# Entries of the first two expert tiles made on chip instead of read back from the table

### What is the reference?

```python
def hier_moe(h, w_grp, w_exp, we_gate, we_up, we_down):
    grp_logits = (hf @ w_grp)                      # 4 groups
    g_idx = jnp.argmax(grp_logits, axis=-1)
    in_grp = exp_logits[group g_idx]               # 8 experts of that group
    top_v, top_i = lax.top_k(in_grp, 2)
    weights = softmax(top_v) * p_grp
    # every token goes to two of 32 experts:
    # y = (silu(x @ we_gate[e]) * (x @ we_up[e])) @ we_down[e], times its weight, added up
...
x = x + mixed                                      # mixed = (...) @ w_o
x = x + hier_moe(rmsnorm(x, norm_ffn), w_grp, w_exp, we_gate, we_up, we_down)
y = rmsnorm(x, norm_final)
```

### Which lines change?

The entries of expert tiles 0 and 1 are no longer read back. An input `first_rows` holds, in every partition, the 256 table slots that these two tiles show. In `place`, VectorE compares each token's slot with all 256 (a 0/1 matrix per tile and choice, `hot`); TensorE multiplies each such matrix by the four values of the token's entry (`first_entries`, once per batch), and `keep_entries` adds the three batches and writes `moe_ent` for two tiles. GpSimd's gathers of these tiles follow its last scatters and wait for that alone. `weigh` of a batch is moved from behind `keep_logits` to the front of `place`. Some semaphores are merged.

```diff
+FIRST_ROWS = np.zeros((P, 2 * P), np.float32)
+for _t, _at, _n, _x, _row in ENTRIES:
+    if _t < 2:
+        FIRST_ROWS[:, _t * P + _at:_t * P + _at + _n] = _x * NT + _row + np.arange(_n)
+NOWHERE, MADE_AT = 4096, 288
...
+        first_rows = sb("first_rows", [P, 2 * P])
+        values, nowhere = sb("ent_values", [P, NTT, 2, 4]), sb("ent_nowhere", [P, 4])
+        first_sum = sb("first_ent_sum", [P, 2, 4])
+        hot = spare[:, 0:2 * D].rearrange("p (j t n) -> p j t n", j=2, t=4)
...
+            sp.dma_start(first_rows[:], a["first_rows"]).then_inc(w_early, 16)
...
-                sp.dma_start(by_group[at:at + n, 0, i, :], table[row:row + n, x4, 0]).then_inc(ent_loaded[i], 16)
+                if i == 2:
+                    sp.dma_start(by_group[at:at + n, 0, i, :], table[row:row + n, x4, 0]).then_inc(ent_third, 16)
...
-                sp.dma_start(by_group[at:at + n, 1:, i, :], table[row:row + n, x4, 1:]).then_inc(ent_loaded[3], 16)
+                sp.dma_start(by_group[at:at + n, 1:, i, :], table[row:row + n, x4, 1:]).then_inc(ent_later, 16)
...
+            pool.wait_ge(first_ent, 1)
             for t in range(2):
-                pool.wait_ge(ent_loaded[t], 32)
                 gather_rows(pool, x[:, t], ent[:, t, 0:1], gathered[t])
-            pool.wait_ge(ent_loaded[2], 32)
-            pool.wait_ge(ent_loaded[3], 16 * 6)
+            pool.wait_ge(ent_third, 32)
+            pool.wait_ge(ent_later, 16 * len(ENTRIES))
...
+            def first_entries(i):
+
+                t0, t1 = BATCHES[i]
+                pe.wait_ge(picked, 2 * i + 2)
+                for u in range(2):
+                    at = rp[:, MADE_AT + 4 * (2 * i + u):MADE_AT + 4 * (2 * i + u) + 4]
+                    if i == 0:
+                        pe.matmul(at, e.ones[:, 0:P], nowhere[:], start=True, stop=False)
+                    for t in range(t0, t1):
+                        for j in range(2):
+                            mm = pe.matmul(at, hot[:, j, t - t0, u * P:(u + 1) * P], values[:, t, j],
+                                           start=(i > 0 and t == t0 and j == 0), stop=(t == t1 - 1 and j == 1))
+                mm.then_inc(ent_made, 1)
...
                         rank(i)
+                    if t == min(t1 + 2, NTT - 1) and t1 < NTT:
+                        first_entries(i)
             rank(len(BATCHES) - 1)
+            first_entries(len(BATCHES) - 1)
...
+            pe.wait_ge(w_early, 32 * EARLY + 16)
...
+                if t == 0:
+                    act_e.wait_ge(first_ent, 2)
                 act_e.activation(act_g[:, t % 2], gu[t % 2][:, 0:DE], ACT.Silu, scale=scale(t)).then_inc(silu, 1)
...
+                st.done(dve.tensor_scalar(values[:, :, j, 0], e.c("token"), 1.0, -float(NOWHERE), ALU.mult, ALU.add))
+                st.done(dve.tensor_scalar(values[:, :, j, 1], s[:, 13 + j], 1.0, -float(NOWHERE), ALU.mult, ALU.add))
+            st.done(dve.memset(nowhere[:, 0:2], NOWHERE / P))
+            st.done(dve.memset(nowhere[:, 2:4], 0.0))
...
-                    st.done(dve.tensor_copy(rent[:, b, j, 2].bitcast(F32), s[:, 9 + j, b]))
-                    st.done(dve.tensor_copy(rent[:, b, j, 3].bitcast(F32), stat[:, 2, b]))
+                    st.done(dve.tensor_copy(values[:, b, j, 2], s[:, 9 + j, b]))
+                    st.done(dve.tensor_copy(values[:, b, j, 3], stat[:, 2, b]))
...
+                if i == 0:
+                    dve.wait_ge(w_early, 32 * EARLY + 16)
+                else:
+                    dve.wait_ge(ent_made, i)
...
-                    do(dve.tensor_copy(slot[:, b, j], s[:, 11 + j, b]))
+                    dve.tensor_tensor(hot[:, j, 0:t1 - t0], first_rows[:].unsqueeze(1).to_broadcast([P, t1 - t0, 2 * P]),
+                                      s[:, 11 + j, b].unsqueeze(2).to_broadcast([P, t1 - t0, 2 * P]),
+                                      ALU.is_equal).then_inc(picked, 1)
+                    st.done(dve.tensor_copy(slot[:, b, j], s[:, 11 + j, b]))
+                    st.done(dve.tensor_copy(rent[:, b, j, 2:4].bitcast(F32), values[:, b, j, 2:4]))
                 st.settle(dve)
                 dve.sem_inc(ent_ready, 1)
+
+            def keep_entries():
+
+                dve.wait_ge(ent_made, len(BATCHES))
+                parts = rp[:, MADE_AT:MADE_AT + 8 * len(BATCHES)].rearrange("p (i x) -> p x i", i=len(BATCHES))
+                do(dve.reduce_sum(first_sum[:].rearrange("p u k -> p (u k)"), parts, X))
+                dve.tensor_copy(ent[:, 0:2, 0:2], first_sum[:, :, 0:2]).then_inc(first_ent, 1)
+                dve.tensor_copy(ent[:, 0:2, 2:4].bitcast(F32), first_sum[:, :, 2:4]).then_inc(first_ent, 1)
...
+                        weigh(i)
                         place(i)
...
-                    if t == t1:
-                        weigh(i)
...
             weigh(end)
             place(end)
+            keep_entries()
             sort_tokens()
...
+                if t == 0:
+                    dve.wait_ge(first_ent, 2)
...
+    a["first_rows"] = FIRST_ROWS
```

More of the change, by code:

```diff
@@ L2190, in stage_experts @@
     ent_ready, entered, w_early, x_zero = sem("ent_ready"), sem("entered"), sem("moe_w_early"), sem("moe_x_zero")
+    picked, ent_made, first_ent = sem("rows_picked"), sem("first_ent_made"), sem("first_ent")
     first_made, first_kept = sem("wo_first_made"), [sem(f"wo_first_kept{c}") for c in range(2)]
-    ent_loaded = [sem(f"ent_loaded{b}") for b in range(4)]
+    ent_third, ent_later = sem("ent_third_loaded"), sem("ent_later_loaded")
     gu_loaded, wd_loaded = ([sem(f"{n}_loaded{b}") for b in range(NW)] for n in ("gu", "wd"))
@@ L2198, in stage_experts @@
     made_y, y_ready = sem("moe_made_y"), sem("moe_y_ready")
-    count_set, order_ready, ordered, fent_loaded, gain_loaded = (sem("count_set"), sem("order_ready"), sem("ordered"),
-                                                                 sem("fent_loaded"), sem("gain_loaded"))
+    count_set, order_ready, ordered, final_loaded = (sem("count_set"), sem("order_ready"), sem("ordered"),
+                                                     sem("final_loaded"))
     f_loaded, f_stored = ([sem(f"f_{n}{b}") for b in range(N_BUFFERS)] for n in ("loaded", "stored"))
@@ L2374, in _ @@
                     sp.dma_start(fent[0:HALF_ROWS, 0:N_EARLY], e.order_d[0:early].rearrange("(i p) k -> p i k", p=HALF_ROWS)
-                                 ).then_inc(fent_loaded, 16)
-                    sp.dma_start(fent[:, N_EARLY:], e.order_d[early:].rearrange("(i p) k -> p i k", p=P)).then_inc(fent_loaded, 16)
+                                 ).then_inc(final_loaded, 16)
+                    sp.dma_start(fent[:, N_EARLY:], e.order_d[early:].rearrange("(i p) k -> p i k", p=P)).then_inc(final_loaded, 16)
                     sp.wait_ge(x1_stored, 16 * NTT)
-                    sp.dma_start(gain, a["norm_final"].to_broadcast([P, D])).then_inc(gain_loaded, 16)
+                    sp.dma_start(gain, a["norm_final"].to_broadcast([P, D])).then_inc(final_loaded, 16)
                 sp.wait_ge(made_gu, t + 3)
@@ L2433, in _ @@
                 if t == TILES - 3:
-                    pool.wait_ge(fent_loaded, 32)
-                    pool.wait_ge(gain_loaded, 16)
+                    pool.wait_ge(final_loaded, 48)
                     results_in(TILES * (GR - 1) // GR)
@@ L2586, in _ @@
             turn(0)
-            pe.wait_ge(w_early, 32 * EARLY)
+            pe.wait_ge(w_early, 32 * EARLY + 16)
             for t in range(TILES):
```

### Where does the old version spend its time?

The page is one execution under the profiler, slowest core; times in us unless marked ns, Lnnn a source line. Parts: engine busy times, 40 slices in busy tenths (PEclk is TensorE's granted clock), DMA queues, the critical chain, the costliest instruction groups (busy, mean ns, idle before and its releaser), DMA issues. The chain is left out here.

```text
span 1700.5 us, 29271 instructions
## 1 busy us (share of the span) xinstructions
PE 1562.1 (92%) x12215; PEld 911.1 (54%) x12215; DVE 612.4 (36%) x1304; ACT 363.5 (21%) x711; POOL 339.6 (20%) x401
## 2 busy tenths in 40 slices
PE   7999987988999999999999999999999389999992
PEld 4664454544687888766767775444455223333320
DVE  4203133433226665552642332344132512222225
ACT  3002143434223333112121111111111211111113
POOL 3001144554110000024242220000001231111123
PEclk9999998999999999999999999999999689999996
DMA  6603487996723220343232114622700559999997
GB/s 224 236 21 112 133 287 279 316 342 220 261 75 107 79 87 26 85 112 93 68 84 60 57 42 154 241 70 78 295 25 38 180 185 403 393 404 405 398 353 247
DMA packets 104437, 309.24 MB, mean 182 GB/s; under 512 B 29272, under 2 KB 39704, under 8 KB 93776
## 3 DMA queue, kind: packets, MB, share of 16 engines
q1 hardware_dynamic: 76928, 232.80, 37.6%
q0 software_dynamic: 26080, 70.26, 13.1%
q10 hardware_dynamic: 1296, 4.29, 0.7%
HBM read 259.02 MB, written 56.14 MB: 185 GB/s over the span
## 5 line engine op out<-in xcount | busy, mean ns | idle before, releaser
L1178 PE MATMUL rw_pp<-rows,rw_w 128*128 128x264 f32 x960 | 218.3, 388 | 0.0
L1495 PE MATMUL gate_p<-rows,gate_w 128*128 128x352 f32 x672 | 206.4, 463 | 0.2 <-DMA gate_w<-in_w_in 0.2
L1178 PEld LDWEIGHTS rw_pp<-rows,rw_w 128*128 128x128 f32 x960 | 182.1, 191 | 33.7 <-issue 2.8
L1495 PEld LDWEIGHTS gate_p<-rows,gate_w 128*128 128x128 f32 x672 | 125.4, 190 | 72.1 <-ACT u_rw L1645 5.2
L2289 PE MATMUL x_p<-wgu,rows 128*32 128x512 f32 (+1 forms) x640 | 126.2, 613 | 7.8 <-issue 5.1
L2289 PE MATMUL x_p<-late,rows 128*32 128x512 f32 (+1 forms) x640 | 125.0, 603 | 2.1 <-ACT rows L2307 2.1
L2488 PE MATMUL x_p<-late 128*128 128x512 f32 x256 | 113.1, 595 | 0.0
L1460 POOL DMA_DIRECT2D t_ring<-t_blocks x128 | 69.3, 549 | 139.3 <-DVE tt L1714 136.6
L2307 ACT ACTIVATE rows<-h_p,vec 128x128 f32<-128x128 f32 x96 | 27.4, 367 | 254.2 <-PE h_p L2284 227.5
L458 POOL DMA_INDIRECT rows<-in_cache_kT,page_index x41 | 41.9, 1021 | 196.6 <-PE fox_b L514 102.4
L934 DVE CUSTOM_DVE_ANT_0 fox_work<-fox_a,fox_work 128x1024 f32<-128x1024 f32 (+7 forms) x64 | 47.0, 754 | 83.5 <-PE fox_a L614 40.2
(11 more groups left out here) (452 smaller groups left out, 2407.8 us busy)
## 6 DMA issues: line engine op xcount, KB each, us to landing
wgu<-in_we_gu SPq DMA_DIRECT2D x16, 2048.0 KB, 20.5
late<-in_we_gu SPq DMA_DIRECT2D x16, 2048.0 KB
wd<-in_we_down SPq DMA_DIRECT2D x16, 1024.0 KB, 22.3
late<-in_we_down SPq DMA_DIRECT2D x16, 1024.0 KB
rows<-in_cache_kT SPq DMA_DIRECT2D x41, 256.0 KB
gate_rows<-u_rw SPq DMA_DIRECT2D x54, 176.0 KB, 1.9
y<-const SPq DMA_DIRECT2D x9, 1024.0 KB, 6.4
rows<-in_cache_v SPq DMA_DIRECT2D x34, 256.0 KB
```

The source lines that it names most:

```text
L1178: mm = pe.matmul(pp[u % 2][:, c, 0:QN], w[:, n % 2, k, :] if n else e.w_first[:, k, :], e.xnT[:, k, at:at + QN], start=(i == 0), stop=(i = ...
L1495: mm = pe.matmul(out[:, 0:GATE_N], gw[:, j % 2, k, :], e.xnT[:, k, at], start=(k == 0), stop=(k == KD - 1))
```

### How long did it take before?

| | |
|---|---|
| time, median of 3 runs | 1707.39 us (1704.3 to 1713.82) |
| profiled execution | 1702.27 us, span 1700.5 us |
| TensorE busy | 1562.1 us, 92% of the span |
| VectorE, ScalarE, GpSimd busy | 612.4, 363.5, 339.6 us |
| TensorE busy in 1320 to 1360 us | 14.24 us of 40, granted clock 0.63 |
| TensorE busy in 1380 to 1440 us | 60.00 us of 60, granted clock 0.99 |
| DMA share in 1440 to 1600 us | 0.99, 399 GB/s |

### Faster or slower?

Change in run time: +0.35%.

Over 22 runs of each kernel, the changed one took 1715.39 us (median, 1705.02 to 1727.26) against 1708.76 us before. The ratio is 1.0035, 95% interval 1.0019 to 1.005: 6.0 us slower, between 3.2 and 8.5 us. Single executions of one kernel differ by more than that, so the two profiled executions (spans 1700.5 and 1714.1 us) must be compared inside the last stage. The first x1 product of 128 rows starts at 1192.48 us before and at 1199.55 us after: 7.07 us of the difference lie ahead of the comparisons, products and gathers that were changed.

The account below looks back on a forecast made before the run. TensorE was taken as gapless until the last x1 tile, then a VectorE, GpSimd and DMA chain set the first expert tile's start, then TensorE again. Sum: -3.7 + 1.7 + 2.0 + 1.9 = +1.9 us; forecast 1709 us, range 1702 to 1715.

Parts of the forecast that it names:

- The likeliest case: Whole kernel: 1709 us, a net +1.9 us; chance 0.80 of staying within 0.5% of before.
- the first batch's products: On busy TensorE: 18 narrow products cost about 1.9 us, at 0.11 us each, estimated from 144 logits matmuls.
- VectorE's two terms: Middle batch's comparing, copying and moved `weigh` keep last logits 2.0 us later; last batch's `place` delays its scatters 1.7 us.
- the gather: Fetch of rows for the first expert tile, after the last scatters: its own 4.88 us stays unchanged.
- it might all fit into VectorE's free time: Before the last logits: moved `weigh` and comparisons fit VectorE's free time, so 2.0 us goes away; no separate chance given.
- TensorE might run the narrow products at no cost: First batch's products run in shadow, removing another 1.9 us; with VectorE's 2.0 also gone, 1705 us; no separate chance given.
- The removed readback of the table: Between last scatter and first gather: 5.0 us becomes the 1.29 us scatter spacing, so the gather starts 3.7 us sooner.
- The two other batches' products and the sum of the entries: Behind the last comparisons: the last batch's products and the sum end while scatters are still being issued, costing nothing.
- a shift of the start is a shift of the end: In the expert tiles: TensorE is full again, so any shift of the first tile's start reaches the end whole.

### Why was the prediction right in its direction and wrong in a term?

**The outcome.** A small loss was forecast, +1.9 us and within 0.5%, and a small loss came: ratio 1.0035, 6.0 us (3.2 to 8.5). The forecast was 1709 us with a range of 1702 to 1715; the ratio put on the 1707.39 us of before is 1713.4 us, near the upper end, and the median of all 22 runs, whose own before was 1708.76 us, is 1715.39 us, just past it. The likeliest case was too low by some 4 us. That the ratio puts it inside the range is owed to its width and to smaller misses that went the other way: one term, the first batch's products, was 7.1 us too low, and against that VectorE's two terms were 0.9 us too high, the gather took 0.5 us less, and 1.1 us came back behind the first expert product.

**The main cause: a run of 18 narrow products on a busy TensorE, priced at 1.9 us, cost 9.0.** In the changed kernel, for the first batch of tokens, TensorE multiplies 16 matrices of zeros and ones by four columns, and twice an all-ones matrix by four, in the middle of its gapless x1 products. They were priced at 0.11 us each, from the logits products. The first fault was the count: the profile records a float32 product twice, the 144 records of logits were 72 products, and 18 products are 36 records. Spread one by one between wide products they cost 3.86 us. The second fault was that the pace was taken as given: with the 18 products one behind the other, the granted clock fell from 1.00 to 0.50 while they were going on, and TensorE was never idle. They took 6.52 us, and the next sixteen records of x1 products, half of whose time was at half clock, 9.43 us instead of 6.95. Together 3.86 + (6.52 - 3.86) + (9.43 - 6.95) = 9.0 us. With these 18 products moved to a time when TensorE is idle (and the middle batch's to another idle time), and the rest of the change kept, the way from the first x1 product to the first expert product fell from 175.85 to 167.14 us (168.29 before the change); with 18 such products on constants as the only addition to the kernel before, it rose to 175.48 us and the kernel was 0.5% slower (ratio 1.0049, 1.0018 to 1.008). With the 18 products spread one by one between wide ones, the clock stayed at 1.00 and the way took 170.99 us.

Two places of the Trainium skill bear on this, both on its page "TensorE: Matmul & The Clock Gate". Its section "LDWEIGHTS (loading the stationary operand)" gives the time of a weight load by the 128 columns of the weights, 107 ns by its formula. The trace agrees at full clock (16 records of logits in 1.71 us, 107 ns each); at half clock a record took 213 ns (3.41 us for 16). Its section "What's actually happening" has the clock set by how busy the array has been, with 1.2 GHz as the level of an idle one. The trace has those two levels, but by its records TensorE was busy without a gap when the clock fell: what it did before was sixteen records of logits and the first of the products of four columns. The same page's table "Why this matters for your kernels" asks that there be no long idle gaps between matmuls, and ahead of this fall there was none: here the measurement decides.

**VectorE's longer chain, priced at +2.0 and +1.7 us, was nearly right.** The comparisons of slots, and `weigh` behind the normalization, were to hold up VectorE. In the middle batch, `weigh` and the comparisons kept the last logits back by 1.61 us, and in the last batch the comparisons kept the scatters back by 1.22 us. A comparison of 768 elements took 0.96 us, as read off the additions of 512 and 1024. The idea that it might all fit into VectorE's free time fell: the last logits waited for VectorE. So did the idea that TensorE might run the narrow products at no cost: it had no idle time there.

**The removed readback of the table, priced at -3.7 us, was right.** The gather of tile 0 is issued 1.29 us after the last scatter instead of 5.00, which is 3.72 us earlier against the scatters. The two other batches' products and the sum of the entries end while scatters are still going out, as was said: the entries are in place at 1365.7 us and the gather goes out at 1367.76. That the gather itself would stay at 4.88 us was a little off: 4.35 us.

**The sum with the measured terms** is 9.0 + 1.6 + 1.2 - 3.7 - 0.5 = +7.6 us up to the first expert product, and at the last down product +6.5 us, 480.65 against 474.13. The missing 1.1 us came back in the expert tiles. There the prediction had TensorE full, so that a shift of the start is a shift of the end. That holds only roughly: TensorE waits for experts' weights for 1.3 us before and 0.5 us after the change, which can make 0.8 of the 1.1 us, and with the first batch's products in idle time for 2.5 us, so that the 1.15 us gained there up to the first expert product were gone at the last down product (474.86 us against 474.13). One execution of each is all there is, so that smaller differences in the expert tiles mean little.

### What carries over to other kernels?

Before work is put on an engine that is full, look for its idle time in the same stage: the same 18 products cost 9.0 us among the x1 products and, 20 us later, where TensorE waited for VectorE, nothing up to the first expert product. A product of 4 columns costs as much as one of 36 (107 ns a record at full clock for both), and a run of them can lower the clock for the wide products behind it; if they can't be moved, spread them between wide ones (3.9 us instead of 9.0). And count instructions in the same unit as the row that prices them: here two records were one float32 product.

### What did the runs show of the hardware that was not expected?

TensorE's granted clock fell to 0.50 about a microsecond into 36 records of 128x128 weights by 4 columns, without any idle time of TensorE, in the changed kernel and again in the kernel before with 18 such products on constants. Behind them wide products ran for several microseconds at half clock (9.43 and 9.21 us for sixteen records instead of 6.95). Logits products of 36 columns, sixteen records in a row, and rank products did not lower it among wide ones in any of the traces, nor did narrow products standing alone between wide ones. What of the run brought the fall about was not taken apart: neither how long it has to be, nor whether the sixteen records of logits right ahead of it had a part.
